# SSD backward pass: VectorE ends a block before it opens the next, exponents and scores issued a block ahead, two steps on other engines

## What was changed

VectorE's order in a step becomes: y of step s-1, state sum, score product of group 0, the two `su`, the `sxw` of the next block (which was GpSimd's), score product of group 1. The product into `sout` moves to ScalarE as a Copy with a scale. TensorE issues the exponents 0 and 1 and the scores of step s+1 in step s; the later group of exponents stays. ScalarE copies the state ahead of the norm's steps. GpSimd puts the state's decay for the next block at the end of its step, and its D times x no longer waits for the `syz` of the step before, but in one step of a layer.

```diff
@@ -40,8 +40,8 @@
     "a_pool_step": ("a_kA", "a_kB", "a_rot"),
     "m_dve_step": ("m_den", "m_dab", "m_rec", "m_ss", "m_u", "m_out", "m_h"),
     "m_act_step": ("m_ln", "m_rs", "m_th", "m_lg", "m_sg"),
-    "s_dve_step": ("s_y1", "s_y2", "s_yz", "s_out"),
-    "s_act_step": ("s_sq", "s_ln", "s_rs"),
+    "s_dve_step": ("s_y1", "s_y2", "s_yz"),
+    "s_act_step": ("s_sq", "s_ln", "s_rs", "s_out"),
     "s_pool_step": ("s_xd", "s_ux"),
 }
 SEM_OF = {step: sem for sem, steps in SHARED.items() for step in steps}
@@ -683,7 +683,7 @@
 
     def pe_s_dH(pe, l, d, n, c, buf):
 
-        pe.wait_ge(*(at("s_xw", l, n) if d == 0 else at("s_xv", l, n)))
+        pe.wait_ge(*(at("s_xw", l, n) if d == 0 else at("s_xw", l, NB - 1 + n)))
         if n > 0:
             pe.wait_ge(*at("s_H", l, d, n - 1))
         elif d == 1:
@@ -700,6 +700,14 @@
         pe.matmul(bank[:, :], lhsT=SL[e][0:66, c * 128:(c + 1) * 128], rhs=SF[e][0:66, :], start=True, stop=False)
         pe.matmul(bank[:, :].rearrange("p (h t) -> p h t", h=4), lhsT=ident_b, rhs=mnegb[:, d * 128:(d + 1) * 128].unsqueeze(1).to_broadcast([128, 4, 128]),
                   start=False, stop=True).then_inc(*sig("s_L", l, s, i))
+
+    def pe_s_S(pe, l, s, c):
+
+        if s > 0:
+            pe.wait_ge(*at("s_PT", l, s - 1, 1))
+        for g in range(2):
+            mm = pe.matmul(ps[0][:, g * 128:(g + 1) * 128], lhsT=BT[:, c * 128:(c + 1) * 128], rhs=CTz[g][:, c * 128:(c + 1) * 128], start=True, stop=True)
+        mm.then_inc(*sig("s_S", l, s))
 
     def pe_s_out(pe, l, s):
         pe.wait_ge(*at("s_out", l, s))
@@ -761,15 +769,10 @@
         for s in range(ns):
             n = s + off
             c = rev[n]
-            for i in range(2):
-                if s > 0:
-                    pe.wait_ge(*at("s_dt", l, s - 1, 2 + i))
-                pe_s_L(pe, l, s, i, c)
-            if s > 0:
-                pe.wait_ge(*at("s_PT", l, s - 1, 1))
-            for g in range(2):
-                mm = pe.matmul(ps[0][:, g * 128:(g + 1) * 128], lhsT=BT[:, c * 128:(c + 1) * 128], rhs=CTz[g][:, c * 128:(c + 1) * 128], start=True, stop=True)
-            mm.then_inc(*sig("s_S", l, s))
+            if s == 0:
+                for i in range(2):
+                    pe_s_L(pe, l, 0, i, c)
+                pe_s_S(pe, l, 0, c)
             pe.wait_ge(*at("s_dt", l, s, 0))
             pe_s_L(pe, l, s, 2, c)
             if n < NB - 1:
@@ -790,6 +793,11 @@
                 mm.then_inc(*sig("s_B", l, s, d))
             if s >= 2:
                 pe_s_out(pe, l, s - 2)
+
+            if s + 1 < ns:
+                for i in range(2):
+                    pe.wait_ge(*at("s_dt", l, s, 2 + i))
+                    pe_s_L(pe, l, s + 1, i, rev[n + 1])
             if s > 0:
                 pe.wait_ge(*at("s_y1", l, s - 1))
             for g in range(2):
@@ -798,6 +806,8 @@
                     hh = g * 4 + h
                     mm = pe.matmul(ps[3][:, hh * 64:(hh + 1) * 64], lhsT=sPT[g][:, h * 128:(h + 1) * 128], rhs=xtok[:, c, hh * 64:(hh + 1) * 64], start=True, stop=True)
                 mm.then_inc(*sig("s_A", l, s, g))
+            if s + 1 < ns:
+                pe_s_S(pe, l, s + 1, rev[n + 1])
         pe_s_out(pe, l, ns - 2)
         pe_s_out(pe, l, ns - 1)
 
@@ -1209,8 +1219,21 @@
             dve.wait_ge(*at("s_out", l, s - 1))
         dve.tensor_tensor(out=syz[:], in0=syb[:], in1=zs[:, c, :], op=ALU.mult)._wait_ge(*at("s_y2" if n > 0 else "s_y1", l, s)).then_inc(*sig("s_yz", l, s))
 
-    def dve_s_out(dve, l, s):
-        dve.tensor_scalar(out=sout[s % 2][:], in0=syz[:], scalar1=srs[:, 0:1], scalar2=None, op0=ALU.mult)._wait_ge(*at("s_rs", l, s)).then_inc(*sig("s_out", l, s))
+    def dve_s_PT(dve, l, s, g):
+
+        if s > 0:
+            dve.wait_ge(*at("s_A", l, s - 1, g))
+        if g == 0:
+            dve.wait_ge(*at("s_S", l, s))
+        dve.tensor_tensor(out=sPT[g][:].rearrange("p (h t) -> p h t", h=4), in0=ps[0][:, g * 128:(g + 1) * 128].unsqueeze(1).to_broadcast([128, 4, 128]),
+                          in1=sDT[0][g][:].rearrange("p (h t) -> p h t", h=4), op=ALU.mult)._wait_ge(*at("s_da", l, s, g)).then_inc(*sig("s_PT", l, s, g))
+
+    def dve_s_xw(dve, l, n, c, d):
+
+        if n >= 2:
+            dve.wait_ge(*(at("s_dH", l, 0, n - 2) if n - 2 < NB - 1 else at("s_dH", l, 1, n - 2 - (NB - 1))))
+        dve.tensor_tensor(out=sxw[n % 2][:].rearrange("p (h x) -> p h x", h=8), in0=xtok[:, c, :].rearrange("p (h x) -> p h x", h=8),
+                          in1=wsp[:, c, 8 + 8 * d:16 + 8 * d].unsqueeze(2).to_broadcast([128, 8, 64]), op=ALU.mult).then_inc(*sig("s_xw", l, n))
 
     def dve_ssd(dve, l):
         rev, off = m_order(l)
@@ -1240,39 +1263,32 @@
         for i in range(5):
             dve.wait_ge(*at("s_tk", l, 20 + i))
         for c in range(NB - 1):
-            if c >= 2:
-                dve.wait_ge(*at("s_dH", l, 0, c - 2))
-            dve.tensor_tensor(out=sxw[c % 2][:].rearrange("p (h x) -> p h x", h=8), in0=xtok[:, c, :].rearrange("p (h x) -> p h x", h=8),
-                              in1=wsp[:, c, 8:16].unsqueeze(2).to_broadcast([128, 8, 64]), op=ALU.mult).then_inc(*sig("s_xw", l, c))
+            dve_s_xw(dve, l, c, c, 0)
             if c > 0:
                 dve_s_H(dve, l, 0, c - 1)
         dve_s_H(dve, l, 0, NB - 2)
-        for n in range(off):
-            dve_s_H(dve, l, 1, n)
+        for n in range(off + 1):
+            dve_s_xw(dve, l, NB - 1 + n, rev[n], 1)
+            if n < off:
+                dve_s_H(dve, l, 1, n)
         for s in range(ns):
             n = s + off
             c = rev[n]
-            for g in range(2):
-                if s > 0:
-                    dve.wait_ge(*at("s_A", l, s - 1, g))
-                if g == 0:
-                    dve.wait_ge(*at("s_S", l, s))
-                dve.tensor_tensor(out=sPT[g][:].rearrange("p (h t) -> p h t", h=4), in0=ps[0][:, g * 128:(g + 1) * 128].unsqueeze(1).to_broadcast([128, 4, 128]),
-                                  in1=sDT[0][g][:].rearrange("p (h t) -> p h t", h=4), op=ALU.mult)._wait_ge(*at("s_da", l, s, g)).then_inc(*sig("s_PT", l, s, g))
             if s > 0:
                 dve_s_y(dve, l, s - 1)
+            if n < NB - 1:
+                dve_s_H(dve, l, 1, n)
+            dve_s_PT(dve, l, s, 0)
             for d in range(2):
                 if (c if d == 0 else n) > 0:
                     if s > 0:
                         dve.wait_ge(*at("s_yz", l, s - 1))
                     dve.tensor_tensor(out=su[d][:].rearrange("p (h x) -> p h x", h=8), in0=ps[4 + d][:, :].rearrange("p (h x) -> p h x", h=8),
                                       in1=wt[:, c, 8 + d * 8:16 + d * 8].unsqueeze(2).to_broadcast([128, 8, 64]), op=ALU.mult)._wait_ge(*at("s_B", l, s, d)).then_inc(*sig("s_u", l, s, d))
-            if n < NB - 1:
-                dve_s_H(dve, l, 1, n)
-            if s > 0:
-                dve_s_out(dve, l, s - 1)
+            if n + 1 < NB - 1:
+                dve_s_xw(dve, l, NB + n, rev[n + 1], 1)
+            dve_s_PT(dve, l, s, 1)
         dve_s_y(dve, l, ns - 1)
-        dve_s_out(dve, l, ns - 1)
 
     def dve_att_tables(dve, l):
 
@@ -1610,6 +1626,7 @@
         act.activation(out=sout[s % 2][:], in_=syz[:], func=AF.Square, accum_out=srs[:, 0:1])._wait_ge(*at("s_yz", l, s)).then_inc(*sig("s_sq", l, s))
         act.activation(out=srs[:, 0:1], in_=srs[:, 0:1], func=AF.Ln, bias=EPS, scale=1.0 / 512)._wait_ge(*at("s_sq", l, s)).then_inc(*sig("s_ln", l, s))
         act.activation(out=srs[:, 0:1], in_=srs[:, 0:1], func=AF.Exp, scale=-0.5)._wait_ge(*at("s_ln", l, s)).then_inc(*sig("s_rs", l, s))
+        act.activation(out=sout[s % 2][:], in_=syz[:], func=AF.Copy, scale=srs[:, 0:1])._wait_ge(*at("s_rs", l, s)).then_inc(*sig("s_out", l, s))
 
     def act_s_y(act, l, s):
         rev, off = m_order(l)
@@ -1661,10 +1678,10 @@
                 if s > 0:
                     act.wait_ge(*(at("s_PT", l, s - 1, g) if d == 0 else at("s_da", l, s - 1, g)))
                 act.activation(out=sDT[d][g][:], in_=ps[1 + i % 2][:, :], func=AF.Exp)._wait_ge(*at("s_L", l, s, i)).then_inc(*sig("s_dt", l, s, i))
+            if n < NB - 1:
+                act_s_hb(act, l, 1, n)
             if s > 0:
                 act_s_rs(act, l, s - 1)
-            if n < NB - 1:
-                act_s_hb(act, l, 1, n)
             if s >= 2:
                 act_s_y(act, l, s - 2)
         act_s_rs(act, l, ns - 1)
@@ -1795,13 +1812,6 @@
         pool.tensor_tensor(out=H32[d][:].rearrange("p (h x) -> p h x", h=4), in0=H32[d][:].rearrange("p (h x) -> p h x", h=4),
                            in1=decS[:, c, d, :].unsqueeze(2).to_broadcast([128, 4, 64]), op=ALU.mult)._wait_ge(*at("s_H", l, d, n - 1)).then_inc(*sig("s_hd", l, d, n))
 
-    def pool_s_xw(pool, l, n, c):
-
-        before = NB - 1 + n - 2
-        pool.wait_ge(*(at("s_dH", l, 0, before) if before < NB - 1 else at("s_dH", l, 1, before - (NB - 1))))
```

(16 more changed lines are left out.)

## What the kernel has to compute

```
acum = cumsum(dt * a);  w = exp(a_end - acum) * dt
h_new = exp(a_end) * h + einsum(w, x, B)
scores = (C B^T) * exp(acum_t - acum_s, masked) * dt_s
y = scores @ x + exp(acum) * (C h)
out = rms_norm((y_forward + y_backward + D * x) * silu(z)) * gain
```

## The kernel as it stood

| what | us |
|---|---|
| median of 3 runs | 2976.46 |
| lowest, highest | 2975.6, 3155.19 |
| the profiled execution | 2984.44 |
| its span, core 0 (the slowest) | 2982.2 |
| spans of the 8 cores | 2952.2 to 2982.2 |

### Its profile

The page is one execution under the profiler, slowest core; times in us unless marked ns, Lnnn a source line. Parts: engine busy times, 40 slices in busy tenths (PEclk is TensorE's granted clock), DMA queues, the critical chain, the costliest instruction groups (busy, mean ns, idle before and its releaser), DMA issues.

```text
span 2982.2 us, 44383 instructions; the slowest of 8 cores (2952.2 to 2982.2 us)
## 1 busy us (share of the span) xinstructions
PE 2339.2 (78%) x15253; PEld 1256.2 (42%) x15432; DVE 1701.9 (57%) x3024; ACT 1207.7 (40%) x2374; POOL 619.6 (21%) x640
## 2 busy tenths in 40 slices
PE   2487666855477979999997967677557798999998
PEld 2354444422245434555543644443224443444444
DVE  1635765455575276666668447654556636666665
ACT  1435666644368131111125446674444923211112
POOL 1312110165360031000003211104656102100000
PEclk9799997955589989999998979887558898999999
DMA  9771003000121344444313100020001233122112
GB/s 192 207 99 15 1 1 49 1 1 1 23 34 31 117 71 71 71 71 72 48 25 126 24 15 1 12 39 1 1 0 23 44 113 57 29 43 43 29 29 113
DMA packets 103493, 144.88 MB, mean 49 GB/s; under 512 B 8296, under 2 KB 73192, under 8 KB 103280
## 3 DMA queue, kind: packets, MB, share of 16 engines
q0 software_dynamic: 76752, 85.18, 19.5%
q1 hardware_dynamic: 26528, 56.86, 5.6%
HBM read 199.94 MB, written 27.26 MB: 76 GB/s over the span
## 4 chain that ended last, share of the span: by engine, by line
PE 51%; DVE 14%; ACT 12%; issue 10%; DMA 6%; POOL 5%; POOLq 0%; DVEq 0%; ACTq 0%; SPq 0%
PE ps L974 15%; PE ps L942 14%; PE ps L907 6%; ACT W_PTa L1698 3%; DMA Y_wm<-w_mod 2%; PE ps L751 2%; PE ps L443 1%; POOL Wx_sDT L1829 1%; POOL X_C L1770 1%; PE ps L405 1%; PE ps L700 1%; ACT Wx_sDT L1663 1%; DVE Y_ntmp L1031 1%; PE ps L626 1%; ACT X_mh L1568 1%
## 5 line engine op out<-in xcount | busy, mean ns | idle before, releaser
L942 PE MATMUL ps<-H_hT,Y_wu 128*128 128x512 bf16 (+1 forms) x2258 | 483.3, 370 | 16.8 <-POOL H_hT L1912 9.1
L974 PE MATMUL ps<-Y_hid,Y_wd 128*128 128x512 bf16 (+1 forms) x2258 | 482.1, 369 | 15.0 <-DVE X_xT L1394 11.7
L1723 ACT ACTIVATE Y_rl<-ps 128x512 f32<-128x512 f32 (+1 forms) x288 | 162.2, 573 | 686.7 <-PE ps L942 676.5
L1394 DVE SCALAR_TENSOR_TENSOR X_xT<-ps,C_modp,X_xT 128x512 f32<-128x512 f32 (+1 forms) x576 | 402.1, 718 | 44.6 <-PE ps L974 6.4
L1370 DVE TENSOR_TENSOR Y_hid<-Y_rl 128x512 bf16<-128x512 f32 (+1 forms) x288 | 195.4, 685 | 278.6 <-ACT Y_rl L1723 278.6
L942 PEld LDWEIGHTS ps<-H_hT,Y_wu 128*128 128x128 bf16 x2304 | 226.9, 99 | 263.6 <-issue 20.7
L974 PEld LDWEIGHTS ps<-Y_hid,Y_wd 128*128 128x128 bf16 x2304 | 224.7, 98 | 260.1 <-issue 20.7
L907 PE MATMUL ps<-Y_yT,H_wo 128*128 128x512 bf16 (+1 forms) x850 | 179.7, 372 | 5.0 <-DVEq L385 2.5
L1698 ACT ACTIVATE W_PTa<-ps 128x1024 bf16<-128x1024 f32 x160 | 148.1, 1072 | 3.1 <-PE ps L881 2.8
L1447 ACT ACTIVATE W_nsq<-X_xT 128x4096 bf16<-128x4096 f32 (+1 forms) x19 | 63.5, 3344 | 205.7 <-PE ps L405 126.2
L700 PE MATMUL ps<-X_SF,X_SL 66*128 66x512 bf16 x136 | 80.1, 589 | 80.2 <-ACT Wx_sDT L1663 79.0
(11 more groups left out here) (269 smaller groups left out, 4170.2 us busy)
## 6 DMA issues: line engine op xcount, KB each, us to landing
xs_scratch<-X_xT SPq DMA_DIRECT2D x8, 2048.0 KB, 11.7
X_xT<-xs_scratch SPq DMA_DIRECT2D x8, 2048.0 KB, 20.3
Y_wu<-w_up POOLq DMA_DIRECT2D x16, 1024.0 KB, 10.2
Y_wd<-w_down POOLq DMA_DIRECT2D x16, 1024.0 KB, 13.0
Y_wm<-w_mod POOLq DMA_DIRECT2D x12, 1024.0 KB, 16.7
W_wm<-w_mod POOLq DMA_DIRECT2D x12, 1024.0 KB, 8.8
Y_xin<-x SPq DMA_DIRECT2D x16, 512.0 KB, 9.4
W_mw<-w_in POOLq DMA_DIRECT2D x8, 1024.0 KB, 10.5
```

The source lines that it names most:

```text
L942: mm = pe.matmul(ps[fc][:, 0:n], lhsT=wu[sl % 2][:, k, fc * 128:(fc + 1) * 128], rhs=hT[:, k, s0:s0 + n], start=k == 0, stop=k == 7)
L974: mm = pe.matmul(ps[4 + c % 4][:, 0:n], lhsT=wd[sl % 2][:, fc, c * 128:(c + 1) * 128], rhs=hid[step % 2][:, fc, 0:n], start=fc == 0, stop= ...
L1394: dve.scalar_tensor_tensor(out=xT[:, c, s0:s0 + n], in0=ps[4 + c % 4][:, 0:n], scalar=modp[l][:, 40 + c, j:j + 1], in1=xT[:, c, s0:s0 + n] ...
L1723: act.activation(out=rl[fc][:, 0:n], in_=ps[fc][:, 0:n], func=AF.Relu)._wait_ge(*at("f_up", l, step, fc)).then_inc(*sig("f_rl", l, step, fc))
```

## On the chip

The edit saved 3.5% of the run time.

The changed kernel takes 2874.33 us (median of 5 runs) beside 2983.36 for the kernel before on the same chip. Some executions of either kernel run some per cent longer, with a lower granted clock on one die; they pull up the median of the kernel before, and the ratio is taken without them. It is 0.965, 95% interval 0.963 to 0.967, so the change saves 99 to 111 us of 2976. Its profiled execution took 2872.07 us with a span of 2870.1 on core 4, the slowest; the one before took 2984.4.

What follows compares the result with a forecast made beforehand. Bound by a ring of waits through four engines in the backward loops, 10.97 us a block. Gains of 60.7 and 53.1, less some 0.5, make 113: 2984.4 to 2871, less 8 for the median, 2863 us; range 2838 to 2895.

Steps and rivals of the forecast that it cites:

- A ring through four engines falls apart: Backward loops: the 10.97 us block ring through VectorE, ScalarE, TensorE and GpSimd becomes one ring per engine.
- The price that decides: Backward block: VectorE products of two SBUF tensors meet GpSimd; the second y sum stands 1.06 us behind an sDT sum.
- B: Rival: meetings of VectorE and GpSimd cost nothing; block 6.7 or 6.1, at 6.3 the kernel takes 2836 us; chance 0.17.
- ScalarE's ring: Backward block: ScalarE's own steps from exponent 0 through state copy, norm and sout to yT writes, 6.8 us.
- The ring of 7.15: Backward block: from first sDT sum through second y sum, yz, H and ScalarE's steps to next sDT sum; taken as 7.2.
- At TensorE's higher level the exponents 2 and 3 come up to a microsecond earlier, which moves the meetings and not this ring: Backward block: a higher TensorE clock shifts when VectorE and GpSimd meet, but leaves the 7.15 us ring unchanged.
- rival C: Second y sum and yz both stand behind GpSimd in every block; block 8.2, kernel 2893 us; chance 0.19.
- Loops 136 and 128: Backward loops of layers 0 and 1 shrink from 197.05 and 181.00 us to 136.4 and 127.9.
- rival A: The forecast itself: backward block 6.9 to 7.5 us, kernel 2854 to 2872 us; chance 0.60.
- lost the sout step, 1.24: VectorE's ring in the backward block: moving sout to ScalarE takes 1.24 us off it, leaving 6.1 with xw added.
- D: Rival: VectorE gets its second input only when GpSimd has nothing ready; blocks 11.3, kernel 2986 us; chance 0.02.
- E: Rival: a misread order keeps a ring through all engines; block over 9.2, gain under 60 us; chance 0.02.

Runs made afterwards that it cites:

- b3: The changed kernel, but exponents 0 and 1 and the scores are issued in their own step again; 0.969 of the kernel before, loops 286 us.
- b4: The kernel before with only xw moved to VectorE and sout to ScalarE; 0.9994 of the kernel before, loops 379.1 for 374.1 us.
- a1: The changed kernel with second y sum, yz and loop xw taking their second input from PSUM, output not the reference's; 0.956 of the kernel before.
- c1: The changed kernel with D times x added to y by TensorE matmuls instead of GpSimd; 0.960 of the kernel before, loops 257.6 us.
- b1: The changed kernel with the matmuls of exponents 0 and 1 made twice; 0.967 of the kernel before, loops 276.2 us.
- a4: The changed kernel with sout back on VectorE, behind the second score product; 0.961 of the kernel before, loops 263.2 us.

## Looking back

### Why the prediction held, and where it did not

- **A ring through four engines falls apart, and the gain comes from there**: right. The mean block went from 10.86 (mostly 10.97) to 7.44 or a little more; the loops gave 106.5 of the 112 us. b3 and b4 divide it: the new orders of VectorE, ScalarE and GpSimd with the moved steps 88, the matmuls ahead 18, the moved steps by themselves nothing (5 more in the loops). The prediction gave no such shares, and the 55 to 75 us that b3 was expected to give back show that the matmuls ahead were overrated.
- **The price that decides, a stand of the second y sum**: right in what it does to the ring, not in its own size. From the sDT sum to yz it is 1.85, against the 1.84 of the forecast (0.06, 1.06 and 0.72). But the y sum begins 0.43 behind the sDT sum and stands 0.69, not 0.06 and 1.06: the first y sum waits for GpSimd's sum into su, which itself stood. The two add up to the same, because the stand ends with GpSimd's instruction whenever it began. a1 has blocks of 6.5 to 6.7 without stands, as B said (6.7 for ScalarE's ring, 6.3 taken), so B itself is out.
- **The Trainium skill, page "SBUF — State Buffer", section "Who interferes with whom"** (the first to issue holds the path for its whole instruction): the trace agrees on who stands, and differs by a little on how long. L1215 above would have begun 0.15 before the sum's end, and so did the one at 675.04. The typical block is 7.31, between the 7.2 taken and the 7.35 by the Trainium skill's rule. a1 adds that an operand in PSUM takes the product out of the meeting, and c1 that a near tie can go to either engine.
- **The ring of 7.15**: right in its order and, the stand apart, in each link but two. sout to yT took 0.63 and not 0.53, because the Copy takes 0.72 and not the 0.63 of Square; and the sum left out the 0.06 that it had named between the sDT sum and the y sum. The two make 7.31 of 7.15. No table load was added: one of 1.28 per layer, as before.
- **"At TensorE's higher level the exponents 2 and 3 come up to a microsecond earlier, which moves the meetings and not this ring"**: wrong, and it is the step that failed. Moved meetings do change the ring: yz meets the second sDT sum and the block takes 8.25. That is rival C's mechanism, in about 5 of 30 blocks instead of all. It costs about 0.95 each, some 5 us, and b1, with a higher clock, had it in 12 or 13 of 30. I had named this condition in C and then left it out of the forecast's own sum.
- **Loops 136 and 128**: measured 138.9 and 132.7 in the same bounds, a gain of 58.2 and 48.3 against 60.7 and 53.1. The 7.3 us missing are 30 distances of 7.44 instead of 7.2.
- **The time**: forecast 2863, measured 2874.33, which is 2 us past the 2854 to 2872 of rival A, though the block of 7.44 is inside its 6.9 to 7.5. By the ratio (99 to 111 us gained), the forecast of 113 lies just past the end of the interval. For the profiled execution the forecast was 2871 and 2872.07 was measured. That this is closer than the loops is luck: the rest of the span on the slowest core was 6 us shorter than before, and the prediction gave no reason for that.
- **VectorE "lost the sout step, 1.24"**: wrong in size. The step costs 0.49, and the rest was a stand. The Trainium skill, page "Perfetto Trace Analysis", section "Optimizing Scalar/DVE Operations" (VectorE ahead of ScalarE where a performance mode is to be had), spoke against the move; I set it aside by the row of 1.24. a4 agrees with the Trainium skill: 0.47 to 0.49 undisturbed against 0.72 on ScalarE, and 4.7 us less in the loops with the step on VectorE.
- **D and E**: no VectorE product stood over two GpSimd operations (on core 4 the longest second y sum is 1.69, the longest yz 1.64), no distance is over 8.34, and E needs 9.2.
- **Slips in the working**: the pair of 1.41 in the earlier trace rows was not without GpSimd, as L1912 began 0.6 before its end; so it shows only that VectorE, which was first, did not stand. ScalarE's ring is 6.8 where it is added up and 6.7 in rival B, and the range begins at 2838, above the 2836 of B that it was meant to reach. None of these moves the forecast.
